# A transformer block on one core: the output projection as seven block products

**Trace summary.** The page is one execution under the profiler, slowest core; times in us unless marked ns, Lnnn a source line. Parts: engine busy times, 40 slices in busy tenths (PEclk is TensorE's granted clock), DMA queues, the critical chain, the costliest instruction groups (busy, mean ns, idle before and its releaser), DMA issues.

```text
span 1168.3 us, 20827 instructions
## 1 busy us (share of the span) xinstructions
PE 1152.2 (99%) x8686; PEld 944.8 (81%) x8686; DVE 660.6 (57%) x1202; ACT 528.6 (45%) x848; POOL 392.4 (34%) x256
## 2 busy tenths in 40 slices
PE   8999999999999999999999999999999999999998
PEld 7998877978789678767777777778888888888887
DVE  4699526454554552543253475552469469378386
ACT  6455432323323443677454554442654344344452
POOL 3444426243544225323341543244240420511400
PEclk9999999999999999999999999999999999999999
DMA  6213323122321141211621221243161622534421
GB/s 257 91 57 104 113 83 109 65 82 81 107 73 67 56 140 52 92 36 37 238 76 61 75 91 55 72 163 99 64 234 58 267 90 90 221 104 158 166 91 72
DMA packets 39455, 124.06 MB, mean 106 GB/s; under 512 B 4657, under 2 KB 9521, under 8 KB 38850
## 3 DMA queue, kind: packets, MB, share of 16 engines
q1 hardware_dynamic: 33744, 111.17, 27.8%
q10 hardware_dynamic: 5106, 11.43, 2.8%
q0 software_dynamic: 512, 0.13, 0.1%
HBM read 112.01 MB, written 9.04 MB: 104 GB/s over the span
## 4 chain that ended last, share of the span: by engine, by line
PE 82%; DVE 8%; ACT 5%; POOL 2%; issue 2%; DMA 1%; SPq 0%; DVEq 0%; ACTq 0%; POOLq 0%
PE pst L1993 23%; PE pst L1995 22%; PE pst L1994 22%; POOL w_lo L907 1%; PE pst L2507 1%; ACT w_hi L1026 1%; PE pst L2499 1%; PE pst L2232 1%; PE pst L2285 1%; PE pst L2484 1%; PE pst L2469 1%; DVE cdif L1513 1%; PE pst L2219 1%; DVE x_lo L1847 1%; PE pst L2524 1%
## 5 line engine op out<-in xcount | busy, mean ns | idle before, releaser
L907 POOL TENSOR_TENSOR w_lo<-raw,w_hi 128x1024 fp32r<-128x1024 f32 x109 | 270.5, 2487 | 484.4 <-ACT w_hi L1026 472.7
L1993 PE MATMUL pst<-h_hi,w_hi 128*128 128x512 f32 (+1 forms) x704 | 257.1, 365 | 1.3 <-DVE h_lo L1486 0.7
L1995 PE MATMUL pst<-h_hi,w_lo 128*128 128x512 f32 (+1 forms) x704 | 243.2, 345 | 0.0
L1994 PE MATMUL pst<-h_lo,w_hi 128*128 128x512 f32 (+1 forms) x704 | 242.9, 345 | 0.0
L1993 PEld LDWEIGHTS pst<-h_hi,w_hi 128*128 128x128 f32 x704 | 133.4, 189 | 25.9 <-issue 5.4
L1026 ACT ACTIVATE w_hi<-raw 128x1024 fp32r<-128x1024 f32 x127 | 133.0, 1052 | 44.9 <-PE pst L1995 40.8
L1994 PEld LDWEIGHTS pst<-h_lo,w_hi 128*128 128x128 f32 x704 | 133.6, 190 | 15.7 <-issue 2.9
L1995 PEld LDWEIGHTS pst<-h_hi,w_lo 128*128 128x128 f32 x704 | 133.3, 189 | 16.0
L1993 PE MATMUL pst<-x_hi,w_hi 128*128 128x512 f32 (+1 forms) x272 | 102.6, 377 | 0.4 <-DVE x_lo L1859 0.4
L1994 PE MATMUL pst<-x_lo,w_hi 128*128 128x512 f32 (+1 forms) x272 | 102.4, 377 | 0.0
L1995 PE MATMUL pst<-x_hi,w_lo 128*128 128x512 f32 (+1 forms) x272 | 102.4, 376 | 0.0
(11 more groups left out here) (370 smaller groups left out, 2412.9 us busy)
## 6 DMA issues: line engine op xcount, KB each, us to landing
raw<-in_weights SPq DMA_DIRECT2D x127, 512.0 KB, 3.4
raw_late<-in_weights SPq DMA_DIRECT2D x34, 512.0 KB, 4.2
raw_free<-in_weights SPq DMA_DIRECT2D x27, 512.0 KB, 3.6
xt<-in_x SPq DMA_DIRECT2D x4, 512.0 KB, 6.0
wait_gate<-stage ACTq DMA_DIRECT2D x8, 256.0 KB, 2.6
gate_t<-wait_gate ACTq DMA_DIRECT2D x1, 2048.0 KB, 9.2
x<-in_x ACTq DMA_DIRECT2D x1, 2048.0 KB, 8.5
out<-x SPq DMA_DIRECT2D x7, 256.0 KB, 2.1
```

Source lines behind the costliest of these rows:

```text
L907: nc.gpsimd.tensor_tensor(w_lo[:, u % W_SLOTS, :], raw_unit(u), w_hi[:, u % W_SLOTS, :].bitcast(F32), ALU.subtract).then_inc(lo_ready, 1)
L1993: M(out, lh, rh, start=(first and i == 0), stop=onto, skip_group_check=onto)
L1994: M(out, lh, rl, start=False, stop=onto, skip_group_check=onto)
L1995: last = M(out, ll, rh, start=False, stop=(final and i == len(terms) - 1), skip_group_check=onto)
```

**Timings so far.**

| measure | value |
|---|---|
| median of three runs | 1169.45 us (1169.36 to 1169.71) |
| the profiled execution | 1170.08 us, span 1168.3 us |
| PE busy | 1152.2 us, 99% of the span |
| DVE busy | 660.6 us, 57% |
| ACT busy | 528.6 us, 45% |
| POOL busy | 392.4 us, 34% |
| granted clock of the tensor engine | full in all 40 slices |

**Reference program.**

```python
for l in range(DEPTH):                       # one layer
    h = _rms(x, norm1_g[l]) * valid
    z = h @ w_in[l]                          # projections for four mixers and four gates
    ...                                      # y_sb, y_ret, y_rw, y_sw: the four mixers
    merged = (gates[:, :, 0] * (y_sb @ p_sb[l]) + gates[:, :, 1] * (y_ret @ p_ret[l])
              + gates[:, :, 2] * (y_rw @ p_rw[l]) + gates[:, :, 3] * (y_sw @ p_sw[l]))
    x = x + merged @ w_o[l]                  # [512 x 1024] @ [1024 x 1024]
    h2 = _rms(x, norm2_g[l])
    u = relu(h2 @ w_up[l])                   # 4096 features
    x = x + (u * u) @ w_down[l]
```

**Patch.** The output projection becomes seven block products too, with an order of its own in which the four block products that tokens 0 to 255 need, and one more, come first; the normalisation of those tokens starts after five products. Its 14 weight units take the path of the down units: VectorE makes the differences of weights and the low parts. `merge_tile` makes the halves and sums of `merged` that the products read. Four up jobs, not two, begin on tokens 0 to 255, in four PSUM banks. The loads of raw weights use the larger set of slots from the output projection on.

```diff
+PRODUCTS = {"wo": [P1, P5, P6, P2, P3, P7, P4], "down": [P1, P5, P6, P2, P7, P3, P4]}
+LESS = {"wo": {1: 0, 2: 1, 5: 2, 6: 2}, "down": {1: 0, 2: 1, 4: 2, 6: 2}}
...
-PHASE_O = [("wo", c, kk) for c in range(2) for kk in range(KD // 2)]
+PHASE_O = [("wo", -1, (m, j)) for m in range(NM) for j in range(2)]
+EARLY = 4
...
-DOWN_NO = {u: i for i, u in enumerate(sorted(UNIT_NO[u] for u in UNITS if u[0] == "w_down"))}
+DOWN_NO = {u: i for i, u in enumerate(sorted(UNIT_NO[u] for u in UNITS if u[0] in ("w_o", "w_down")))}
...
-            jobs(KD // 2 + 2)
+            jobs(8)
             g("norm2_tables")
-            for b in range(NB):
...
+            jobs(2)
+            g("norm2", 0)
+            jobs(1)
+            g("norm2", 1)
+            jobs(1)
+            g("norm2_turn", 0)
+            g("norm2_turn", 1)
+            g("norm2_low", 0)
+            jobs(1)
+            g("norm2_low", 1)
+            jobs(1)
+            g("up_units")
             g("up_early", 0)
...
 # ScalarE
-                A(x_hi[:, k, :], merged[:, k, :], ACT.Copy, scale=0.5).then_inc(m_hi, 1)
+                p = k // 2
+                if k % 2 == 0:
+                    A(u_hi[:, p, U11, :], merged[:, k, 0:TH], ACT.Copy, scale=0.5).then_inc(u_hi_ready, 1)
+                else:
+                    A(u_hi[:, p, U12:U22 + 1, :], halves(merged[:, k, :]), ACT.Copy, scale=0.5).then_inc(u_hi_ready, 1)
+                    act.wait_ge(usum_ready, p + 1)
+                    A(s_hi_[:, p], msum[:, p % 2], ACT.Copy, scale=0.5).then_inc(u_hi_ready, 1)
...
-                act.wait_ge(job_out["wo"], NB + b + 1)
+                act.wait_ge(job_out["down"], 5 if b < 2 else NM)
...
 # VectorE
             def merge_tile(k):
-                dve.wait_ge(m_hi, k + 1)
-                V.scalar_tensor_tensor(out=x_lo[:, k, :], in0=merged[:, k, :], scalar=0.5,
-                                       in1=x_hi[:, k, :].bitcast(F32), op0=ALU.mult, op1=ALU.subtract)\
-                    .then_inc(m_lo, 1)
+                p, n = k // 2, JOB_NO[("proj", BRANCH_SW, k)]
+                if k % 2 == 0:
+                    dve.wait_ge(u_hi_ready, 3 * p + 1)
+                    V.scalar_tensor_tensor(out=u_lo[:, p, U11, :], in0=merged[:, k, 0:TH], scalar=0.5,
+                                           in1=u_hi[:, p, U11, :].bitcast(F32), op0=ALU.mult, op1=ALU.subtract)\
+                        .then_inc(u_lo_ready, 1)
+                else:
+                    dve.wait_ge(job_out["proj"], 3 * KD + k + 1)
+                    u11, u21, u12, u22 = (merged[:, 2 * p + h // 2, TH * (h % 2):TH * (h % 2) + TH] for h in range(4))
+                    sums = msum[:, p % 2]
+                    link(V.tensor_tensor(sums[:, 0], u21, u22, ALU.add))
+                    link(V.tensor_tensor(sums[:, 1], sums[:, 0], u11, ALU.subtract))
+                    V.tensor_tensor(sums[:, 2], u21, u11, ALU.subtract)
+                    V.tensor_tensor(sums[:, 3], u12, sums[:, 1], ALU.subtract).then_inc(usum_ready, 1)
+                    dve.wait_ge(u_hi_ready, 3 * p + 2)
+                    V.scalar_tensor_tensor(out=u_lo[:, p, U12:U22 + 1, :], in0=halves(merged[:, k, :]), scalar=0.5,
+                                           in1=u_hi[:, p, U12:U22 + 1, :].bitcast(F32), op0=ALU.mult, op1=ALU.subtract)\
+                        .then_inc(u_lo_ready, 1)
+                    dve.wait_ge(u_hi_ready, 3 * p + 3)
+                    V.scalar_tensor_tensor(out=ms_lo[:, p], in0=sums, scalar=0.5, in1=s_hi_[:, p].bitcast(F32),
+                                           op0=ALU.mult, op1=ALU.subtract).then_inc(u_lo_ready, 1)
+                weight_sums(UNIT_NO[units_of(JOBS[n])[0]] + SUM_AHEAD)
+                weight_lows(converted_after(n))
...
-                elif kind == "down":
+                elif kind in ("wo", "down"):
                     m, j = b
                     weight_sums(UNIT_NO[units_of(JOBS[n])[0]] + SUM_AHEAD)
                     weight_lows(converted_after(n))
...
 # TensorE
-                elif kind == "wo":
...
-                elif kind == "down":
+                elif kind in ("wo", "down"):
                     m, j = b
-                    which = PRODUCTS[m][0]
...
+                    which, banks, onto = PRODUCTS[kind][m][0], BANKS[kind][m], m in ONTO[kind]
+                    if j == 0 and onto:
+                        pe.wait_ge(job_out["down"], NM * (a + 1) + ONTO[kind][m] + 1)
...
                         if t == 0:
                             pe.wait_ge(u_lo_ready, operand_split(a, which, p))
...
             def up_early(i):
                 n = JOB_NO[("up", 0, i)]
-                s = job_begin(n)
+                pe.wait_ge(job_out["proj"], 4 * KD)
+                pe.wait_ge(*low_done(UNIT_NO[units_of(JOBS[n])[0]]))
                 pe.wait_ge(h2lo_ready, 2 * KD)
                 for k in range(KD):
-                    up_product(s, UNIT_NO[units_of(JOBS[n])[0]], k, slice(0, T // 2))
+                    up_product(up_bank(n), UNIT_NO[units_of(JOBS[n])[0]], k, slice(0, T // 2))
```

More of the change, by code:

```diff
@@ L94 @@
 U11, U12, U22, S1, S2, S3, S4 = range(7)
[L95 to L101, removed]
+P1, P5, P6, P2, P7, P3, P4 = ((U11, (0, 0)), (S1, (0, 1)), (S2, (1, 1)), (U12, (1, 0)), (S3, (0, 0)), (S4, (1, 1)),
+                              (U22, (1, 0)))
+PRODUCTS = {"wo": [P1, P5, P6, P2, P3, P7, P4], "down": [P1, P5, P6, P2, P7, P3, P4]}
+NM = 7
+LESS = {"wo": {1: 0, 2: 1, 5: 2, 6: 2}, "down": {1: 0, 2: 1, 4: 2, 6: 2}}
+BANKS = {"wo": [(4, 5), (6, 7), (4, 5), (1, 3), (6, 7), (4, 5), (4, 5)],
+         "down": [(4, 5), (6, 7), (4, 5), (1, 3), (4, 5), (6, 7), (4, 5)]}
+ONTO = {"wo": {2: 0, 4: 1, 5: 2, 6: 5}, "down": {2: 0, 4: 2, 5: 1, 6: 4}}
+GOES_TO = {"wo": [(0, 0), (1, 1), (0, 1), (0, 0), (0, 1), (1, 1), (1, 0)],
+           "down": [(0, 0), (1, 1), (0, 1), (0, 0), (1, 1), (0, 1), (1, 0)]}
+PHASE_O = [("wo", -1, (m, j)) for m in range(NM) for j in range(2)]
+EARLY = 4
 def up_jobs(c):
@@ L134, in units_of @@
     if kind == "wo":
-        return [("w_o", b, a)]
+        return [("w_o", a, b)]
     if kind == "up":
@@ L151, in source_of @@
 def source_of(u):
-    if u[0] != "w_down":
+    if u[0] not in ("w_o", "w_down"):
         return u
-    (r, q), j = PRODUCTS[u[2][0]][1], u[2][1]
+    (r, q), j = PRODUCTS["wo" if u[0] == "w_o" else "down"][u[2][0]][1], u[2][1]
+    if u[0] == "w_o":
+        return "w_o", r, j, q
     return "w_down", 4 * u[1] + 2 * r + j, q
@@ L159 @@
 SOURCE_NO = [SOURCES.index(source_of(u)) for u in UNITS]
-FFN0 = UNIT_NO[("w_up", UP_ORDER[0])]
+UP0 = UNIT_NO[("w_up", UP_ORDER[0])]
+FFN0 = UNIT_NO[("w_o", -1, (0, 0))]
 RAW_MORE = 7
@@ L174 @@
     RAW_FILL.append(_c[RAW_AT[-1]])
-LESS_UNIT = {UNIT_NO[("w_down", c, (m, j))]: UNIT_NO[("w_down", c, (LESS[m], j))]
-             for c in range(NFC) for m in LESS for j in range(2)}
-DOWN_NO = {u: i for i, u in enumerate(sorted(UNIT_NO[u] for u in UNITS if u[0] == "w_down"))}
+LESS_UNIT = {UNIT_NO[("w_down", c, (m, j))]: UNIT_NO[("w_down", c, (LESS["down"][m], j))]
+             for c in range(NFC) for m in LESS["down"] for j in range(2)}
+LESS_UNIT.update({UNIT_NO[("w_o", -1, (m, j))]: UNIT_NO[("w_o", -1, (LESS["wo"][m], j))]
+                  for m in LESS["wo"] for j in range(2)})
+DOWN_NO = {u: i for i, u in enumerate(sorted(UNIT_NO[u] for u in UNITS if u[0] in ("w_o", "w_down")))}
 SUM_NO = {u: i for i, u in enumerate(sorted(LESS_UNIT))}
@@ L208, in pack_weights @@
             m = ps[u[1]][0][:, 256 * u[2]:256 * u[2] + 256]
-        elif u[0] in ("w_o", "w_down"):
-            m = {"w_o": w_o, "w_down": w_down}[u[0]][0][256 * u[1]:256 * u[1] + 256, 512 * u[2]:512 * u[2] + 512]
+        elif u[0] == "w_o":
+            rows = [P * (4 * u[2] + 2 * kk + u[1]) for kk in range(2)]
+            m = np.concatenate([w_o[0][k:k + P, 512 * u[3]:512 * u[3] + 512] for k in rows], 0)
+        elif u[0] == "w_down":
+            m = w_down[0][256 * u[1]:256 * u[1] + 256, 512 * u[2]:512 * u[2] + 512]
         else:
@@ L440, in build @@
         s_lo_ = place("u_sum_lo", [P, FC // 2, 4, TH], F32R, at=at)
+        h2n = place("h2n", [P, NB, D], at=[at[0]])
         usq = place("usq", [P, 2, 2, T], at=at)
         usum = place("usum", [P, 2, 4, TH], at=at)
-        h2n_at = [at[0]]
-        h2n = place("h2n", [P, NB, D], at=at)
-        ss2 = place("ss2", [P, 2, NB], at=at)
+        late_at = [SBUF_END - 4 * 2 * 4 * T]
+        assert at[0] <= late_at[0]
+        at = [lor_end]
+        ms_lo = place("m_sum_lo", [P, FC // 2, 4, TH], F32R, at=at)
+        ss2 = place("ss2", [P, 2, NB], at=[at[0]])
+        msum = place("msum", [P, 2, 4, TH], at=at)
         at = [SBUF_BASE + 4 * P]
@@ L449, in build @@
         raw_more.append(place(f"raw_free{RAW_FREE - 1}", [P, UW], at=[lor_end - 4 * 2 * T]))
-        raw_more += [place(f"raw_late{i}", [P, UW], at=h2n_at) for i in range(RAW_MORE - RAW_FREE)]
+        raw_more += [place(f"raw_late{i}", [P, UW], at=late_at) for i in range(RAW_MORE - RAW_FREE)]
```

(137 more changed lines are left out.)

11 lines of the change are left out of this document (4 added, 7 removed).

**Predicted.** The tensor engine was taken to set the time, with VectorE feeding it nearly full. Some 13 us of waiting less 4.8 us saved gives 8.2 us, plus a little for smaller waits: 1178 us, range 1169.8 to 1185.

**After the run.** Change in run time: +0.9%.

The changed kernel takes 1180.11 us (median of four runs, 1179.39 to 1181.25) beside 1169.58 us for the kernel before in the same session: ratio 1.009, 95% interval 1.0077 to 1.0102. It is slower by about 10.5 us.

What follows compares the result with a forecast made beforehand.

Steps and rivals of the forecast that it cites:

- Saving: Tensor engine, output projection: 24 fewer products save 5.4 us, two more up jobs by halves cost 0.6; net gain 4.8 us.
- VectorE's list: VectorE, last branch's first projection to second block product's second half: 37 us of work plus 2.2 and 2, done near 811.5.
- waits for ScalarE: In VectorE's work before the second half of the second block product: an estimated 2 us of waits on ScalarE.
- the 2.2 us put down for low parts stretched while GpSimd works: In the same VectorE work: 2.2 us for the overlap with GpSimd that stretched 0.69 to 2.88 us.
- Waiting: Tensor engine, projections and first two block products: waits some 13 us for VectorE; later room counted as no recovery.
- a little for smaller waits: Added to the 8.2 us net loss for smaller waits, with no place and no size given.

**Why the prediction of 1178 us, some 8 us slower, came out near.**

**The main cause.** The change saves products on the tensor engine but gives VectorE more work than fits beside the last eight projection jobs and the first two of the seven block products, and the tensor engine waits for it. With the sums of the merged halves and their low parts left out, all products kept, the kernel took 1166.5 us in place of 1180.1, and the six waits between 780 and 810 us (9.3 us) were gone. Leaving out only the differences of weights saved 4.5 us, and leaving out both saved no more than the sums alone.

The table gives, in us after VectorE's first gate operation of the last branch, where the output projection and the first up job on all tokens (a whole job) begin. For the kernel before, which has two early up jobs and not four, the second figure is where two more would have ended, 849.50 + 48 x 0.227.

| kernel | output projection | first whole up job | measured time, us |
|---|---|---|---|
| before | 19.9 | 90.1 | 1169.6 |
| changed | 25.7 | 98.8 | 1180.1 |
| sums of merged halves and their low parts left out | 19.2 | 86.5 | 1166.5 |
| differences of weights left out | 23.1 | 94.3 | 1175.6 |
| both left out | 18.8 | 86.2 | 1166.7 |
| all work kept, each merge step one projection job later | 21.7 | 100.2 | 1181.0 |

**Saving, forecast 4.8 us.** 24 products of 512 columns less, 0.6 us given back because two more up jobs run in halves. The kernel with the sums left out shows it with VectorE out of the way: 3.1 us under the kernel before by the medians, and it still has a wait of 1.45 us before the first whole up job. 4.8 - 1.45 = 3.35, so the saving is there but for some 0.3 us.

**VectorE's list, forecast 41 us, done near 811.5.** This is the work from the first gate operation to the low part of weights that the second half of the second block product needs. It took 39.4 us and was done near 809.7. Its terms were as read from like operations: four sums of 0.42 us and low parts of 0.41, 0.68 and 1.23 us per pair, four weight differences and four low parts of 1.22. The waits for ScalarE were estimated at 2 us and measured 4 x 0.53. Two terms were off and cancelled by luck: the 2.2 us put down for low parts stretched while GpSimd works did not occur, as GpSimd had nothing to do there, and 2.3 us of idling at the first projections (1.30 and 0.97) had not been counted. Consecutive operations of 1.22 us also start only 1.13 apart, which makes up for the rest. The Trainium skill, page "VectorE: DVE Perf Modes", section "The TRN2 errata — SBUF-src ops pay a fixed extra latency per instruction", gives (N + 151)/0.96 ns for a float32 addition of N elements. Estimates worked out from it are 424 ns for 256 elements and 1224 ns for 1024; the trace of the changed kernel agrees with 0.42 and 1.22 us. By these durations four sums of 256 cost 1.7 us where one operation over 1024 elements costs 1.2.

**Waiting, forecast 13 us and no recovery later.** The six gaps cost 10.3 us, and a slower clock after one of them about 1.5. That is 11.8, close to the 12.2 us by which the changed kernel takes longer than the kernel with the sums left out up to the first whole up job. Much of the rest is that behind each of the other five waits the next product started 0.33 or 0.34 us later in place of 0.227. Read the other way: without waits the half product is due 27.3 us after the first gate operation (as in the kernel with the sums left out) and the list took 39.4, which makes 12.1 us in place of 13. The remaining block products then ran without waits and made nothing up, as forecast.

**What was left out.** The prediction added "a little for smaller waits" and named no mechanism. There was one: the second halves of the four early up jobs follow each other every 2.9 us, and VectorE with ScalarE did not clear them at that rate. In the changed kernel VectorE's timeline has

```profile
859.75 0.69 DVE L1629 SCALAR_TENSOR_TENSOR usq<-pst,usq 128x512 f32<-128x512 f32 x1 [3.49 <-ACT usq L1219]
...
863.36 1.25 DVE L1640 TENSOR_TENSOR usum<-usq 128x256 f32<-128x256 f32 x1
...
868.42 0.69 DVE L1629 SCALAR_TENSOR_TENSOR usq<-pst,usq 128x512 f32<-128x512 f32 x1 [0.20 <-ACT usq L1219]
```

8.7 us for two jobs, where the tensor engine takes 5.8. The first whole up job waits 1.44 us for its slot, which the operation at 868.42 empties. Some 0.8 us of this is the sum at 863.36, which took 1.25 us in place of 0.43 while GpSimd was at work: ScalarE's step on the sums, and its copy of the third job behind that, come after it. With the sums of merged halves or the differences of weights left out, or both, or the merge steps later, the job waited 1.44 or 1.45 just the same. The kernel before, with two early jobs, has no such wait. That fewer early jobs would remove it was not tried.

**The sum.** -4.8 + 11.8 + 1.4 = 8.4 us. The profiled executions differ by 9.3 us in span, the medians by 10.5. The later starts behind the five waits are about half a microsecond. Another 0.4 us is found in the first down stage, from its first product to that of the next up stage: 38.5 us in place of 38.1, for which no cause was found. The last 1.2 us lie between executions: the profiled one of the changed kernel is its fastest, 0.7 us under the median, and that of the kernel before is 0.5 us above.

**What to carry to other kernels.**

A cheaper product must be paid for with the sums that it needs: add up what they cost on the engine that makes them, between the moment its input exists and the moment the first product reads its result, and compare that with the tensor engine's own work in that interval. An engine with a share of 57% over the whole kernel can be full in just that interval, as VectorE was here (15.79 of 16 us before the change, though some 5.5 of them were low parts stretched while GpSimd worked). If the list is too long, changing its order moves the waits and keeps their end; only shortening it helps, and only until it fits.

**What the runs showed of the hardware.**

**A wait of 2.26 us was followed by half the clock.** In the changed kernel the tensor engine had waited 4.5 of the last 11.8 us (1.35, 0.92 and 2.26) when it went on at 791.78, and behind the third wait its products start 0.43 us apart in place of 0.227. The windows view:

```profile
792.00:794.60 2.60, 2.60 (x7) 2.02 (x8) 2.60 (x4) 0.39 (x1) 0.00 (x0) 0.50 0.00 0
```

The granted clock of 0.50 is the lower level, 1.2 GHz; seven products at 0.43 cost about 1.5 us more. The Trainium skill, "TensorE: Matmul & The Clock Gate", section "Wait — 56ns, not 53.3ns?", gives a start-to-start of N / 1.2 GHz with a cold array, 427 ns for 512 columns; the trace agrees with 0.42 to 0.43 us. Later waits, of 3.15 us at 809.80 among them, were followed by full clock, and with the differences of weights left out a wait of 2.23 us was too. With each merge step one projection job later a wait of 3.95 us was followed by half the clock again (0.50 granted from 803.8 to 806.8):

```profile
803.79 0.63 PE L2028 MATMUL pst<-w_lo,u_hi 128*128 128x512 f32 x1
804.22 0.63 PE L2029 MATMUL pst<-w_hi,u_lo 128*128 128x512 f32 x1
```

So in these runs the length of the wait alone does not tell which clock follows. In the changed kernel the slower clock was a consequence of the waiting and about an eighth of its price of 11.8 us.

**VectorE and GpSimd.** Before the change a low part of VectorE, of 0.68 us elsewhere, took 2.88 at 774.40 while GpSimd made its own:

```profile
771.97 4.76 POOL L907 TENSOR_TENSOR w_lo<-raw,w_hi 128x1024 fp32r<-128x1024 f32 x2 [0.34 <-ACT w_hi L1026]
```

The prediction counted such a stretch for the changed kernel as well, but GpSimd had no work from 774.4 to 835.7 us there, and no operation of the list was stretched. At 863.36, with GpSimd at work again from 861.92 to 864.32, a sum of 0.43 us took 1.25:

```profile
861.92 2.40 POOL L928 TENSOR_TENSOR w_lo<-raw_late,w_hi 128x1024 fp32r<-128x1024 f32 x1 [14.04 <-ACT w_hi L1047]
```
The Trainium skill, "SBUF — State Buffer", section "Terms", says that the two engines arbitrate for one port pair and that the loser fully blocks; these rows agree with that. Moving low parts of weights from GpSimd to VectorE took away such stretches in this stage and put the low parts' own length, 1.22 us each, on VectorE's list.
